# A gathered-expert layer on eight cores: the second batch's query products dealt out behind the slots

**Trace summary.** One profiled execution on the slowest core, in us unless ns is written; L12 is line 12 of the kernel. 1 busy time (PEld: TensorE's weight loads), 2 busy tenths in 40 slices (PEclk: granted clock), 3 DMA queues, 4 the chain that ended last, 5 costly groups with the idle time before them and its releaser, 6 DMA issues.

```text
span 380.3 us, 5359 instructions; the slowest of 8 cores (375.2 to 380.3 us)
## 1 busy us (share of the span) xinstructions
PE 237.0 (62%) x1999; PEld 140.2 (37%) x1999; DVE 244.4 (64%) x610; ACT 124.9 (33%) x269; POOL 83.9 (22%) x90
## 2 busy tenths in 40 slices
PE   3779999999999999624708643225344063332564
PEld 3446899895986365321303300001020010000232
DVE  2798989484889934629294653796447984444454
ACT  2758438559689322043210200121023110000002
POOL 0000000000044001602204351208223064232400
PEclk9999999999999999965756855555555555555597
DMA  7999999996989993998973699999999999999992
GB/s 182 312 314 315 331 338 323 311 328 172 322 221 314 339 335 138 288 303 295 277 275 112 221 267 302 341 323 336 333 325 340 331 333 332 341 324 334 333 351 85
DMA packets 22491, 111.23 MB, mean 292 GB/s; under 512 B 3088, under 2 KB 3504, under 8 KB 14400
## 3 DMA queue, kind: packets, MB, share of 16 engines
q0 software_dynamic: 10928, 72.37, 57.7%
q1 hardware_dynamic: 11152, 38.33, 31.6%
q10 hardware_dynamic: 384, 0.18, 0.2%
HBM read 110.61 MB, written 0.26 MB: 291 GB/s over the span
## 4 chain that ended last, share of the span: by engine, by line
PE 35%; DMA 31%; DVE 13%; issue 7%; POOL 4%; ACT 4%; SPq 2%; another core or an unknown queue 2%; POOLq 0%; DVEq 0%; ACTq 0%
DMA uv<-uv_d,idx 22%; PE ps L646 9%; PE ps L449 6%; PE ps L451 5%; PE ps L450 5%; DMA ring<-wgr_d 5%; PE ps L456 4%; POOL uv L433 3%; DMA uv<-uv_d,last_idx 3%; DVE junk L1433 1%; DVE M L1220 1%; SPq L372 1%; PE ps L662 1%; POOL uv L440 1%
## 5 line engine op out<-in xcount | busy, mean ns | idle before, releaser
L646 PE MATMUL ps<-uv,diag 128*32 128x256 f32 x512 | 65.2, 599 | 113.5 <-DVE diag L1440 112.0
L1433 DVE CUSTOM_DVE_ANT_0 junk<-h1dup,uv 128x1024 f32<-128x1024 f32 x64 | 78.6, 1228 | 57.8 <-DMA uv<-uv_d,idx 57.6
L433 POOL DMA_INDIRECT uv<-uv_d,idx x62 | 69.1, 1115 | 156.9 <-PE ps L646 121.9
L646 PEld LDWEIGHTS ps<-uv,diag 128*32 128x32 f32 x512 | 12.6, 136 | 161.9 <-DVE diag L1440 159.3
L1044 ACT ACTIVATE gz<-z 128x1 f32<-128x1 f32 x64 | 12.7, 202 | 133.7 <-DVE z L1433 133.6
L449 PE MATMUL ps<-ht_hi,whi 128*128 128x256 f32 (+1 forms) x128 | 37.1, 290 | 0.2 <-DVE ht_lo L1092 0.2
L451 PE MATMUL ps<-ht_hi,wlo 128*128 128x256 f32 (+1 forms) x128 | 36.5, 285 | 0.0
L450 PE MATMUL ps<-ht_lo,whi 128*128 128x256 f32 (+1 forms) x128 | 36.4, 284 | 0.0
L1440 DVE TENSOR_SCALAR diag<-sel,gz,wts 128x32 f32<-128x32 f32 x64 | 19.0, 298 | 16.3 <-ACT gz L1044 16.3
L407 POOL DMA_DIRECT2D wo<-wo_d x8 | 4.4, 579 | 104.5 <-PE ps L451 104.5
L449 PEld LDWEIGHTS ps<-ht_hi,whi 128*128 128x128 f32 x128 | 24.1, 188 | 3.6 <-issue 2.4
(11 more groups left out here) (194 smaller groups left out, 396.9 us busy)
## 6 DMA issues: line engine op xcount, KB each, us to landing
ring<-wgl_d SPq DMA_DIRECT2D x16, 512.0 KB, 17.9
ring<-wq_d SPq DMA_DIRECT2D x16, 512.0 KB, 14.8
ring<-wrnn_d SPq DMA_DIRECT2D x12, 512.0 KB, 17.4
ring<-wgr_d SPq DMA_DIRECT2D x8, 512.0 KB, 16.4
ring<-wpa_d SPq DMA_DIRECT2D x8, 512.0 KB, 8.5
wo<-wo_d POOLq DMA_DIRECT2D x8, 512.0 KB, 12.9
ring<-wxp_d SPq DMA_DIRECT2D x4, 512.0 KB, 14.8
ring<-wpb_d SPq DMA_DIRECT2D x4, 512.0 KB, 15.8
```

The costliest lines, as they stand in the source:

```text
L433: G.indirect_dma_start(uv[j % BUFS][:, :], None, uv_d, bass.IndirectOffsetOnAxis(ap=idx[:, j:j + 1], axis=0))\
L646: last = mm(ps[g * BATCH:(g + 1) * BATCH, bank, 0:GC], stationary, moving[:, g * GC:(g + 1) * GC], start=start, stop=stop)
L1433: V.tensor_tensor_reduce(junk[:, :], h1dup[:, j // BATCH_SLOTS, :], uv[j % BUFS][:, 0:D], 1.0, 0.0, ALU.mult, ALU.add, z[:, j:j + 1]).then ...
```

**Old kernel.**

| | us |
|---|---|
| median of the three runs | 394.19 |
| the three runs | 394.32, 381.6, 394.19 |
| the profiled execution | 382.14 |
| its span on the slowest core (core 5) | 380.3 |
| spans of the eight cores | 375.2 to 380.3 |
| PE busy, share of the span | 237.0, 62% |
| DVE busy | 244.4, 64% |
| ACT busy | 124.9, 33% |
| POOL busy | 83.9, 22% |

**Reference program.**

```python
def peer_retrieve(h, w_q, sub_keys):
    q = jnp.einsum("nd,de->ne", h, w_q).reshape(N, PEER_HEADS, 2, PEER_HALF)
    s = jnp.einsum("nhpd,hpkd->nhpk", q, sub_keys)
    sv, si = lax.top_k(s, PEER_TOPK)
    comb = (sv[:, :, 0, :, None] + sv[:, :, 1, None, :]).reshape(N, PEER_HEADS, PEER_TOPK * PEER_TOPK)
    cv, ci = lax.top_k(comb, PEER_TOPK)
    ...
    return ids, wts                    # 8 heads x 16 experts for each token
def step(args):                        # peer_experts
    u = expert_u[ic]
    z = jax.nn.gelu(jnp.einsum("cd,ced->ce", hc, u))
    v = expert_v[ic]
    return jnp.einsum("ce,ced->cd", wc * z, v)
```

**Patch.**

- `slot(j)` comes first in PE's loop.
- The product of a second-batch round is cut into its eight weight tiles. One tile (eight matmul instructions) follows each of eight slots: slots 4 to 11 for round 2, slots 13 to 20 for round 3.
- ACT copies the finished queries behind the gelu of slot 12 (21 for round 3); PE transposes them behind slot 13 (22); ACT copies those behind the gelu of slot 14 (23); PE forms the scores behind slot 15 (24).
- `duplicated(1)` and `residual(1)` move from ahead of slot 8 to behind slot 25 on PE, with two more waits (`gb_ready` 2 and `q_ready` 4), and `duplicates(1)` behind the gelu of slot 26 on ACT.

DVE, POOL and SP are as before, and so are all buffers and PSUM banks.

```diff
--- before.py
+++ after.py
@@ -69,6 +69,10 @@
 RING = 20
 BUFS = 8
 LATE_BUFS = 2
+
+
+QUERY_AT = (4, 13)
+DUP_AT = 25
 
 
 PIECES = ((0, 1), (2, 3))
@@ -668,15 +672,16 @@
                     nc.tensor.transpose(ps[:, H1T_BANK[b][j], 0:P], xn[:, b, j * P:(j + 1) * P], ident[:, :])\
                         .then_inc(h1t_done, 1)
 
-            def query_product(b, n):
-                for k in QUERY_ORDER:
+            def query_product(b, n, ks=QUERY_ORDER):
+                for k in ks:
                     if n == 0:
                         pe.wait_ge(*((h1t_dve, b + 1) if k % 2 else (h1t_act, GROUPS * b + k // 2 + 1)))
                     if b == 0:
                         pe.wait_ge(*ring_full((f"q{n}", k)))
                     last = grouped(Q_BANK[2 * b + n], h1t[:, b, k % 2, k // 2, :], ring[:, ring_slot((f"q{n}", k)), :],
                                    k == QUERY_ORDER[0], k == QUERY_ORDER[-1])
-                last.then_inc(q_done, 1)
+                if k == QUERY_ORDER[-1]:
+                    last.then_inc(q_done, 1)
 
             def query_transposes(rd):
                 pe.wait_ge(q_ready, rd + 1)
@@ -746,19 +751,21 @@
             pe.wait_ge(h1dup_ready, 2)
             normal_transposes(1)
             for j in range(SLOTS):
-                if j == 4:
-                    query_product(1, 0)
-                    query_transposes(2)
-                    pe.wait_ge(ce_ready, 1)
-                    scores(2)
-                if j == 8:
-                    query_product(1, 1)
-                    query_transposes(3)
-                    scores(3)
+                slot(j)
+                for n, first in enumerate(QUERY_AT):
+                    if 0 <= j - first < C:
+                        query_product(1, n, QUERY_ORDER[j - first:j - first + 1])
+                    if j == first + C + 1:
+                        query_transposes(2 + n)
+                    if j == first + C + 3:
+                        pe.wait_ge(ce_ready, 1)
+                        scores(2 + n)
+                if j == DUP_AT:
                     pe.wait_ge(h1_ready, 2)
+                    pe.wait_ge(gb_ready, 2)
                     duplicated(1)
+                    pe.wait_ge(q_ready, 4)
                     residual(1)
-                slot(j)
                 if j == BATCH_SLOTS:
                     pe.wait_ge(ce_ready, 2)
                     collected(2)
@@ -1002,9 +1009,11 @@
                     S_.activation(h1t[:, b, 0, g, :], ps[:, H1T_BANK[b][0], g * BATCH:(g + 1) * BATCH], ACT.Identity,
                                   bias=ln1_cols[:, 1, 0, g:g + 1], scale=ln1_cols[:, 0, 0, g:g + 1]).then_inc(h1t_act, 1)
 
-            def queries(rd):
+            def query_kept(rd):
                 act.wait_ge(q_done, rd + 1)
                 S_.activation(q[:, rd % 2, :], ps[:, Q_BANK[rd], 0:HEAD_COLS], ACT.Copy).then_inc(q_ready, 1)
+
+            def transposes_kept(rd):
                 act.wait_ge(qt_done, rd + 1)
                 S_.activation(qt[:, rd % 2, :], ps[:, QT_BANK[rd], 0:HEAD_COLS], ACT.Copy).then_inc(qt_ready, 1)
 
@@ -1024,24 +1033,28 @@
 
             deviation_of(0)
             even_chunks(0)
-            queries(0)
+            query_kept(0)
+            transposes_kept(0)
             rows_kept(0)
-            queries(1)
+            query_kept(1)
+            transposes_kept(1)
             rows_kept(1)
             duplicates(0)
             weights_exp(0)
             deviation_of(1)
             even_chunks(1)
             for j in range(SLOTS):
-                if j == 4:
-                    queries(2)
-                if j == 8:
-                    queries(3)
-                    duplicates(1)
                 if j in RETRIEVE_AT:
                     weights_exp(RETRIEVE_AT[j])
                 act.wait_ge(z_ready, j + 1)
                 S_.activation(gz[:, j:j + 1], z[:, j:j + 1], ACT.Gelu_apprx_tanh).then_inc(gz_ready, 1)
+                for n, first in enumerate(QUERY_AT):
+                    if j == first + C:
+                        query_kept(2 + n)
+                    if j == first + C + 2:
+                        transposes_kept(2 + n)
+                if j == DUP_AT + 1:
+                    duplicates(1)
                 if j == BATCH_SLOTS + 1:
                     deviation_of(2)
             deviation_of(3)
```

**Forecast.** It took the DMA engines' gathers, 3.15 us each, as the bound. Core 0's span of 377.4 less 8.4 us of regained transfer plus 0.6 gave 369.6, the slowest; with 1.84 around the span 371.4 us, range 368 to 384.

**After the run.** The kernel now needs 2.5% less time.

The changed kernel takes 0.9753 of the time of the one before, 95% interval 0.9722 to 0.9785: 2.5% less. The medians over all ten runs of each are 373.11 and 387.18 us, but in some executions of either kernel two cores ran over 10 us longer at a lower clock, cores 0 and 1 in the profiled one of the changed kernel, and the ratio leaves these out; the seven others of the changed kernel took 370.51 to 373.17 us.

What follows compares the result with a forecast made beforehand.

Steps and rivals of the forecast that it cites:

- What bounds, and the chain behind the gaps: Gathers of 3.15 us set the pace; DMA stands still twice on core 5 as POOL waits for PE, DVE, ACT.
- The block ahead of slot 4: ACT no longer meets the queries before gelu 4: 6.92 us go, gather 13 at 194.46, 0.6 us of gap left.
- The block ahead of slot 8: PE and ACT freed ahead of slot 8: buffers freed every 1.7 us against 3.15 per gather, second gap goes entirely.
- The pieces: Query tiles between PE's slots run at clock 0.50: 4.4 us more PE time in all, costing nothing.
- ACT's new waits: ACT waits behind gelu 12, 14, 21, 23 and 26: 11.6 us in all, costing nothing under the queued gathers.
- The sum: Transfer regained in 196 to 222 us, at 333 GB/s: 11.6 us on core 5, 8.4 on core 0, less 0.6.
- rival B: Gaps close but the refilled stretch runs at 298 GB/s: 374.1 us; chance 0.14.
- the lower bound: If 222 to 240 us also rises to 333 GB/s, another 1.9 us goes and the time is 369.5.
- the sign asked for: Windows of 10 us from 200 on should show 325 GB/s or more.
- A: The forecast itself: both DMA gaps close; 371.4 us, by itself 369 to 373.5; chance 0.73.
- C: The gap was hidden anyway, the partner using the pair's bandwidth: full refund 382 us, half 377; chance 0.08.
- D: ACT's waits behind gelu 12 to 26 land on the path, kernel slower: 383.0 us, perhaps near 390; chance 0.05.

**Why the prediction was right, point by point.**

**What bounds, and the chain behind the gaps: right, and shown.** The two gaps are separate: 1.0% for the second, 1.5% for the first by ACT's order alone. The chain of the first, gelu 4 to diagonal 4 to retrieval 1, was the reading of one wait and two rows of the timeline, and the run with one line moved in ACT's list confirms it.

**The block ahead of slot 4: right.** Gather 8 of the kernel before, on core 5:

```profile
177.85 1.40 POOL L433 DMA_INDIRECT uv<-uv_d,idx  x1 [16.81 <-PE ps L646]
```

From gather 8 to gather 13 it is 193.17 - 176.65 = 16.5 us in place of 201.38 - 177.85 = 23.5: 7.0 us against the predicted 6.92. The remainder of the gap was taken as 0.6 us and measured 1.1 of transfer.

**The block ahead of slot 8: right.** Gather 16 is out at 199.13 and the gap is gone. Gathers 13 to 20 came at 1.2 to 2.4 us spacing (1.7 to 2.1 expected), under the 3.15 us of a transfer.

**The pieces: the cost of nothing was right, the clock for 11 of the 16 tiles.** I had the tiles at the granted clock 0.50 and 0.85 us each. On core 5 that is so for the first three and for all eight of round 3. For the five between, with products and tiles back to back, the clock rises, as in the windows above (0.75, then 1.00), and a tile takes about half:

```profile
193.50 1.08 PE L650 MATMUL ps<-uv,diag 128*32 128x256 f32 x8
194.35 1.08 PE L650 MATMUL ps<-ring,h1t 128*32 128x256 f32 x8
...
196.21 0.60 PE L650 MATMUL ps<-uv,diag 128*32 128x256 f32 x8
196.65 0.60 PE L650 MATMUL ps<-ring,h1t 128*32 128x256 f32 x8
...
224.47 1.08 PE L650 MATMUL ps<-ring,h1t 128*32 128x256 f32 x8
```

From 193.50 to 194.35 are 0.85 us at 0.50, from 196.21 to 196.65 0.44 at 1.00. The tile at 224.47, of round 3, is at 0.50 again. I had reasoned from tiles alone between waits, and in the catching up behind a retrieval there are no waits between them.

**ACT's new waits: right in kind, smaller.** Priced at 11.6 us together if uncovered. On core 5 (changed kernel, ACT only) the copy of round 2's queries found them ready, and the four others waited 1.8 to 2.0 us each (two of them shown):

```profile
201.19 0.38 ACT L1014 ACTIVATE q<-ps 128x256 f32<-128x256 f32 x1 [1.17 <-issue]
...
233.65 0.38 ACT L1014 ACTIVATE q<-ps 128x256 f32<-128x256 f32 x1 [2.04 <-PE ps L650]
...
250.60 1.27 ACT L1027 ACTIVATE h1dup<-ps 128x512 f32<-128x512 f32 x2 [1.96 <-PE ps L712]
```

That the queued gathers cover such holds was the argument; the whole blocks moved to slots 12 and 25 show it with holds of 6 to 8 us and four to six gathers queued.

**The sum: right in size, its parts mis-sized.** I had core 5 gain 11.6 - 0.6 = 11.0 us in 196 to 222 us and nothing behind. It gained 26 x (293 - 184)/333 = 8.5 there and 18 x (337 - 298)/333 = 2.1 in 222 to 240, 10.6 in all. Both bounds of that term came true at once: the refilled stretch ran at 293 and not 333 (rival B), and the stretch behind it rose to 333 (the lower bound), and they cancelled. That they did is luck. That the recovered rate in the first window would be 333 is the step that missed: the sign asked for was 325 GB/s or more in every window of 10 us from 200 on, and core 5 moved 303 and 290 in the first two and then 347 and 330. The lower bound took core 5's 298 GB/s for 222 to 240 us, but core 0, the slowest of the forecast, moved 312 there: 1.1 us and not 1.9. The slowest core of the forecast was core 0 at 369.6; in the seven runs that the ratio rests on core 0 has 364 to 368 us, and the slowest is core 5, 7 or 4 at 368 to 371.

**The rivals.** A holds for the time: 370.5 to 373.2 us. B holds for the first window, at 293 GB/s, and is made up in the second, so its 374.1 did not come. C fell: it had 377 to 382 us, and core 5's span is 10.8 us shorter where the gaps lasted 10.6. D fell.

**What to carry to other kernels.**

When transfers set the pace, price a stall of an engine by how many transfers are queued while it lasts, not by its length: the same two blocks cost 2.5% ahead of slots 4 and 8 and, ahead of slots 12 and 25, no more than the tiles do, with 14.4 us of DVE waiting still. Look for a helper engine with a strict list (here ACT) that stands at one wait with an urgent, tiny instruction queued behind it; moving the one line may bring more than half of what moving the work brings. And count what is gained in bytes and over the whole neighbourhood of the gap, since the rates on both sides of it change too.

**What the runs showed of the hardware that was not expected.**

The rate of the gathers is lower for some 10 us after the DMA engines have run short, at a full share. Over the 64 cores of the first eight profiles (the two kernels and the first six experiments), the 21 whose lowest two microseconds between 173 and 187 us averaged under 200 GB/s moved 292 GB/s in the mean in 186 to 194 us, the 30 that never fell below 260 moved 323. The low rate is not only the far side of a fast restart: over the twelve microseconds from the restart on, the 21 cores moved some 298 in the mean. Nor is it a law: core 5 with only the second block moved was at 326 GB/s in 205 to 222 us, right behind its first gap, the other seven cores were at 324 or less. Two cores of one run, the change run again, first core 3 and then core 6:

```profile
177.00:179.00 2.00, 1.71 (x16) 0.20 (x8) 2.00 (x4) 0.20 (x1) 1.46 (x3) 0.50 0.12 49
186.00:194.00 8.00, 2.97 (x28) 1.33 (x32) 7.69 (x24) 2.11 (x5) 1.59 (x1) 0.50 0.99 302
```

```profile
177.00:179.00 2.00, 1.51 (x16) 0.39 (x8) 1.79 (x12) 0.84 (x1) 1.39 (x3) 0.50 1.04 365
186.00:194.00 8.00, 5.61 (x72) 2.53 (x76) 7.89 (x20) 1.01 (x5) 3.92 (x3) 0.68 0.99 344
```

A gap made on purpose brought all eight cores down to 255 to 293. From the means the low rate is worth 8 x (1 - 292/323) = 0.8 us of transfer beside the gap itself, an estimate; how much of either ends up in the time is another matter, since in that run a part was made up later. Why the rate is lower was not found; the rows gathered are excluded.
